# A first stage on the transposed input by chunks, and twelve query units moved to the first attention items

## The diff under test

- The input is no longer read as `x`. The first stage loads `xT`, the transposed copy in chunks of 416 tokens that the kernel already used for the residual (1664 KB a chunk, two buffers; chunk 0 in four pieces). Transposes, their copies and the row of gains go away.
- Per chunk, ScalarE squares all of `xbuf` (`sq`). For chunk 0 eight fp32 matmuls with a matrix of 1/1024 sum over channels; for the other four GpSimd first adds the eight blocks to one (`tree`), and one fp32 matmul does the rest (`ms`). Ln and Exp follow on ScalarE, and VectorE writes `hT` with eight `scalar_tensor_tensor` of 128x416 (`ht`). The work of chunk c+1 is laid between the units of chunk c; the first key unit of a chunk waits for `hT` block by block.
- `qb` takes two units at once: two mean matmuls into banks 5 and 6, one Ln and one Exp of 128x832.
- Weight block 0 is loaded at once, the other seven of the ring behind the third quarter of chunk 0. The order of first use is now k, k, q, q, v, v.
- The twelve query units of query blocks 4 to 7 and chunks 2 to 4 leave the first stage. They run, one unit at a time (`ra`, `rb`), as filler beside the first 14 attention items, mixed evenly with the pool group. Their four weight blocks are loaded a second time.

```diff
...
+SQUARES = ((1, 0, 0, 0), (1, 1, 0, 1), (2, 0, 1, 0), (2, 1, 1, 1), (3, 0, 1, 5), (3, 1, 2, 0), (4, 0, 2, 4), (4, 1, 2, 5))
+MEANS = ((0, 4), (1, 3), (2, 2), (3, 1))
...
     def unit(typ, i, c):
         step("qa", typ, i, c, banks=[bk.rot(0, 5)], blocks=[(typ, i, 0)])
-        flush()
         waiting.append((typ, i, c))
-
-    def flush():
-        while waiting:
-            step("qb", *waiting.pop(), banks=[bk.use(5)])
-
-    def turn():
-        nt[0] += 1
-        return bk.use(6 + nt[0] % 2)
-
-    def xb(t):
-        step("xb", t, banks=[turn()])
+        if len(waiting) == 3:
+            step("qb", waiting.pop(0), waiting.pop(0))
...
-    step("gain", banks=[bk.use(0), bk.use(1)])
-    step("xa", 0)
-    for t in NEW_TILES[0]:
-        if t < 3:
-            step("xa", t + 1)
-        xb(t)
-        if t < 3:
-            values(t)
+            step("v", t, sq, banks=[bk.use(7)], blocks=[("v", 0, 0), ("v", 1, 0)])
+
+    def mean(c):
+        step("ms", c, banks=[bk.use(7)])
+
+    def norms(c, ks):
+        for k in ks:
+            step("ht", c, k)
+
+    for p in range(4):
+        step("sq", 0, p)
+    mean(0)
+    norms(0, range(8))
...
+            for cs, p, cw, nw in SQUARES:
+                if (cw, nw) == (c, n):
+                    step("sq", cs, p)
+                    if p == 1:
+                        step("tree", cs)
+            if (c, n) in MEANS:
+                mean(c + 1)
+            n0 = (3, 2, 2, 2, 1)[c]
+            if 0 <= n - n0 < len(TILES[c]):
+                values(TILES[c][n - n0])
+            if (c, n) in NORMS:
+                norms(c + 1, NORMS[c, n])
+        if c == 1:
+            step("setup", banks=[bk.use(7)])
...
     step("toeplitz")
     for i in range(4, 8):
-        for c in range(NCH):
+        for c in range(EARLY):
             unit("q", i, c)
-    flush()
+    step("qb", waiting.pop(0), waiting.pop(0))
...
+    def query_parts():
+
+        its = [(i, c) for c in range(EARLY, NCH) for i in range(4, 8)]
+        for k in range(len(its) + 1):
+            if k < len(its):
+                yield "ra", its[k]
+            if k:
+                yield "rb", its[k - 1]
+
+    def first_step(kind, a):
+        if kind == "ra":
+            nra[0] += 1
+            step(kind, *a, banks=[bk.use(4 + nra[0] % 2)], blocks=[("q", a[0], 1)])
+            return True
+        if kind == "rb":
+            step(kind, *a, banks=[bk.rot(6, 2)])
+            return True
+        return pool_step(kind, a, lambda: bk.rot(6, 2))
+
+    nra = [0]
...
+    first = sorted([((k + 0.5) / len(qs), 0, p) for k, p in enumerate(qs)] + [((k + 0.5) / len(ps), 1, p) for k, p in enumerate(ps)], key=lambda e: e[0:2])
+    first = [p for _, _, p in first]
...
+        def x_load(e, c):
+            for p in range(2):
+                e.dma_start(out=xbuf[:, c % 2, 4 * p:4 * p + 4, :].rearrange("p k c -> p (k c)"), in_=xT[2 * c + p]).then_inc(x_in[2 * (c % 2) + p], 16)
...
+            load(0)
+
+            e.wait_ge(x0_in[2], 16)
+            for i in range(1, RING):
...
+                if kind == "tree":
+
+                    c, = a
+                    n = 4 * (c - 1)
+                    e.wait_ge(xsq_done, 4 + 2 * (c - 1) + 1)
+                    e.tensor_tensor(out=sqf[:, 0:2, :], in0=sqf[:, 0:2, :], in1=sqf[:, 2:4, :], op=ALU.add).then_inc(tree, 1)
+                    e.wait_ge(xsq_done, 4 + 2 * (c - 1) + 2)
+                    e.tensor_tensor(out=sqf[:, 4:6, :], in0=sqf[:, 4:6, :], in1=sqf[:, 6:8, :], op=ALU.add).then_inc(tree, 1)
+                    e.tensor_tensor(out=sqf[:, 0:2, :], in0=sqf[:, 0:2, :], in1=sqf[:, 4:6, :], op=ALU.add).then_inc(tree, 1)
+                    e.tensor_tensor(out=sqf[:, 0, :], in0=sqf[:, 0, :], in1=sqf[:, 1, :], op=ALU.add).then_inc(tree, 1)
...
+                if kind == "sq":
+                    c, p = a
+                    if c == 0:
+                        ks = slice(2 * p, 2 * p + 2)
+                        e.wait_ge(x0_in[p], 16)
+                    else:
+                        ks = slice(4 * p, 4 * p + 4)
+
+                        e.wait_ge(*full(("ms", c - 1)))
+                        e.wait_ge(x_in[2 * (c % 2) + p], 16 * ((c + 1) // 2))
+                    e.activation(out=sqf[:, ks, :], in_=xbuf[:, c % 2, ks, :], func=AF.Square).then_inc(xsq_done, 1)
+                elif kind == "ms":
+                    c, = a
+                    b, u = banks[0]
+                    e.wait_ge(filled[b], u)
+                    if c >= 2:
+                        e.wait_ge(h_done, 8 * (c - 1))
+                    e.activation(out=rsx[:, c % 2, :], in_=pb[b][:, 0:CH], func=AF.Ln, bias=EPS).then_inc(emptied[b], 1)
+                    e.wait_ge(emptied[b], u)
+                    e.activation(out=rsx[:, c % 2, :], in_=rsx[:, c % 2, :], func=AF.Exp, scale=-0.5).then_inc(rx_done, 1)
...
-                    i = units.index(a) + 1
-                    e.wait_ge(filled[b], u)
-                    if i > 4:
-                        e.wait_ge(*gone(("qa",) + units[i - 5]))
-                    e.activation(out=rst[:, i % 4, :], in_=pb[b][:, 0:CH], func=AF.Ln, bias=EPS).then_inc(emptied[b], 1)
-                    e.wait_ge(emptied[b], u)
-                    e.activation(out=rst[:, i % 4, :], in_=rst[:, i % 4, :], func=AF.Exp, scale=-0.5).then_inc(rs_done, 1)
+                    n = units.index(a[0]) // 2 + 1
+                    e.wait_ge(mean_full, n)
+                    if n > 2:
+                        e.wait_ge(*gone(("qa",) + units[2 * n - 6]))
+                        e.wait_ge(*gone(("qa",) + units[2 * n - 5]))
+                    e.activation(out=rst[:, n % 2, :, :], in_=pb56[:, :, 0:CH], func=AF.Ln, bias=EPS).then_inc(mean_gone, 1)
+                    e.wait_ge(mean_gone, n)
+                    e.activation(out=rst[:, n % 2, :, :], in_=rst[:, n % 2, :, :], func=AF.Exp, scale=-0.5).then_inc(rs_done, 1)
...
+                elif kind == "ra":
+                    b, u = banks[0]
+                    n = later_q.index(a) + 1
+                    e.wait_ge(filled[b], u)
+                    if n == 1:
+
+                        e.wait_ge(pu_mix, NG_GATES * NCH)
+                    if n > 2:
+                        e.wait_ge(*full(("rb",) + later_q[n - 3]))
+                    e.activation(out=sq2[:, n % 2, :], in_=pb[b][:, 0:CH], func=AF.Square).then_inc(sq2_done, 1)
+                elif kind == "rb":
+                    b, u = banks[0]
+                    n = later_q.index(a) + 1
+                    e.wait_ge(filled[b], u)
+                    if n > 2:
+                        e.wait_ge(*gone(("ra",) + later_q[n - 3]))
+                    e.activation(out=xrx[:, n % 2, :], in_=pb[b][:, 0:CH], func=AF.Ln, bias=EPS).then_inc(emptied[b], 1)
+                    e.wait_ge(emptied[b], u)
+                    e.activation(out=xrx[:, n % 2, :], in_=xrx[:, n % 2, :], func=AF.Exp, scale=-0.5).then_inc(rs2_done, 1)
...
-                    e.scalar_tensor_tensor(out=hp[0:n, t % 4, :], in0=xbuf[0:n, t % XS, :], scalar=st[0:n, t, 2:3], in1=gain_bc[0:n, :], op0=ALU.mult, op1=ALU.mult).then_inc(hp_done, 1)
-                elif kind == "xb":
-                    t, = a
-                    n = 128 if t < NT else 32
-                    b, u = banks[0]
-                    e.wait_ge(filled[b], u)
-                    e.tensor_copy(out=hT[:, :, tile_cols(t)], in_=pb[b][:, :].bitcast(BF16).rearrange("p (k c) -> p k c", k=8)[:, :, 0:n]).then_inc(emptied[b], 1)
+                if kind == "ht":
+                    c, k = a
+                    if c == 0 and k == 0:
+                        e.wait_ge(par_in, 16)
+                    e.wait_ge(rx_done, c + 1)
+                    e.scalar_tensor_tensor(out=hT[:, k, cols(c)], in0=xbuf[:, c % 2, k, :], scalar=gain8[:, k:k + 1], in1=rsx[:, c % 2, :], op0=ALU.mult, op1=ALU.mult).then_inc(h_done, 1)
...
+                    if first:
+
+                        e.wait_ge(h_done, 8 * c + kc + 1)
                     ins = e.matmul(pb[b][:, 0:CH], lhsT=wb[:, kc, :], rhs=src[:, kc, cols(c)], start=(kc == 0), stop=(kc == 7))
...
+                if kind == "ms":
+                    c, = a
+                    b, u = banks[0]
+                    if u > 1:
+                        e.wait_ge(emptied[b], u - 1)
+                    if c == 0:
+                        e.wait_ge(ones_done, 2)
+                        for k in range(8):
+                            e.wait_ge(xsq_done, k // 2 + 1)
+                            ins = e.matmul(pb[b][:, 0:CH], lhsT=ones_f, rhs=sqf[:, k, :], start=(k == 0), stop=(k == 7))
+                    else:
+                        e.wait_ge(tree, 4 * c)
+                        ins = e.matmul(pb[b][:, 0:CH], lhsT=ones_f, rhs=sqf[:, 0, :], start=True, stop=True)
+                    ins.then_inc(filled[b], 1)
...
```

(69 more changed lines are left out.)

168 lines of the change are left out of this document (62 added, 106 removed).

## The program it belongs to

```python
def rmsnorm(x, gain):
    return x * rsqrt(mean(x * x, axis=-1) + EPS) * gain

h = rmsnorm(x, norm_gain)
q, k, v, ag, pu, pg, ma, mp = split(h @ w_in)      # 1024, 256, 256, 1024, 1024, 1024, 1024, 1024
q, k = rmsnorm(q per head, q_gain), rmsnorm(k per head, k_gain)        # 16 and 4 heads of 64
attn_o = sliding-window attention with sinks and relative bias (window 128, chunks of 64)
pool_o = (trailing means over 2, 4, 8, 16 tokens of pu, minus pu) @ pool_w * pool_scale
a = (attn_o * silu(ag)) @ w_attn_br
p = (pool_o * silu(pg)) @ w_pool_br
y = x + (sigmoid(ma) * a + sigmoid(mp) * p) @ w_out
# also returned: the newest normalised keys, values and pool inputs
```

## The kernel as it stood

| | |
|---|---|
| time, median of 3 | 742.08 us (740.98 to 792.31) |
| the profiled execution | 742.84 us |
| its span on the slowest core | 741.3 us |
| spans of the 8 cores | 730.9 to 741.3 us |
| TensorE busy | 666.0 us (90%) |
| ScalarE busy | 337.9 us (46%) |
| VectorE busy | 296.9 us (40%) |
| GpSimd busy | 171.3 us (23%) |
| projection matmuls from `hT` | 2000, 382.3 us busy |
| mean granted TensorE clock | 0.972 |

### Its profile

One profiled execution on the slowest core, in us unless ns is written; L12 is line 12 of the kernel. 1 busy time (PEld: TensorE's weight loads), 2 busy tenths in 40 slices (PEclk: granted clock), 3 DMA queues, 4 the chain that ended last, 5 costly groups with the idle time before them and its releaser, 6 DMA issues.

```text
span 741.3 us, 12247 instructions; the slowest of 8 cores (730.9 to 741.3 us)
## 1 busy us (share of the span) xinstructions
PE 666.0 (90%) x3868; PEld 349.8 (47%) x3868; DVE 296.9 (40%) x466; ACT 337.9 (46%) x596; POOL 171.3 (23%) x233
## 2 busy tenths in 40 slices
PE   4778787999999999986777999999986999999998
PEld 2444444555555555542322444444443555555554
DVE  2465543330003355445778344544642211221243
ACT  4376744883333333356776775767531111111100
POOL 3000001000007867230010123222310332233310
PEclk9999978999999999998999999999998999999999
DMA  8968847112120213130012343544587455443373
GB/s 202 243 185 100 118 113 118 30 29 43 30 43 15 41 18 58 15 57 1 1 22 75 58 72 57 73 73 71 87 191 206 97 122 136 105 104 57 58 184 149
DMA packets 36270, 64.08 MB, mean 86 GB/s; under 512 B 3665, under 2 KB 18193, under 8 KB 36210
## 3 DMA queue, kind: packets, MB, share of 16 engines
q0 software_dynamic: 17552, 31.27, 27.6%
q1 hardware_dynamic: 18656, 32.05, 16.1%
q10 hardware_dynamic: 2, 0.00, 0.0%
HBM read 82.39 MB, written 12.64 MB: 128 GB/s over the span
## 4 chain that ended last, share of the span: by engine, by line
PE 66%; ACT 10%; issue 8%; DMA 7%; POOL 4%; DVE 4%; ACTq 0%; SPq 0%; DVEq 0%; POOLq 0%
PE psum L965 56%; DMA ring<-wts 3%; ACT ga L699 2%; PE psum L1044 2%; ACT arena L729 2%; PE psum L1070 2%; PE psum L1074 2%; PE psum L1021 2%; ACT ga L674 2%; DMA yT<-xrx 1%; ACT ga L701 1%; PE psum L1060 1%; DMA yT<-pw_sb 1%; POOL arena L634 1%; POOL arena L638 1%
## 5 line engine op out<-in xcount | busy, mean ns | idle before, releaser
L965 PE MATMUL psum<-hT,ring 128*128 128x416 bf16 x2000 | 382.3, 346 | 13.4 <-DVE hT L810 5.0
L965 PEld LDWEIGHTS psum<-hT,ring 128*128 128x128 bf16 x2000 | 195.0, 99 | 178.8 <-issue 35.8
L585 POOL DMA_DIRECT2D ring<-wts x116 | 63.3, 548 | 321.1 <-PE psum L965 308.4
L729 ACT ACTIVATE arena<-psum 128x1024 bf16<-128x1024 f32 (+1 forms) x70 | 65.2, 932 | 27.9 <-PE psum L1044 25.6
L788 ACT ACTIVATE arena<-psum 128x416 bf16<-128x416 f32 x48 | 24.8, 517 | 111.7 <-PE psum L965 111.6
L933 DVE SCALAR_TENSOR_TENSOR arena<-arena,psum 128x416 f32<-128x416 bf16 x48 | 28.2, 588 | 105.1 <-PE psum L965 105.1
L863 DVE TENSOR_TENSOR arena<-arena 128x1024 bf16<-128x1024 bf16 (+1 forms) x70 | 46.3, 666 | 53.3 <-ACT arena L729 38.9
L965 PE MATMUL psum<-ga,ring 128*128 128x416 bf16 x320 | 64.3, 345 | 0.0
L965 PE MATMUL psum<-gp,ring 128*128 128x416 bf16 x320 | 63.0, 340 | 0.0
L965 PE MATMUL psum<-qm,ring 128*128 128x416 bf16 x320 | 58.1, 339 | 4.3 <-DVE xrx L947 1.9
L891 DVE TENSOR_TENSOR arena<-arena 128x860 f32<-128x860 f32 (+1 forms) x20 | 21.4, 1072 | 74.0 <-ACT arena L753 67.4
(11 more groups left out here) (84 smaller groups left out, 632.8 us busy)
## 6 DMA issues: line engine op xcount, KB each, us to landing
ring<-wts POOLq DMA_DIRECT2D x116, 256.0 KB, 4.7
gp<-x SPq DMA_DIRECT2D x16, 512.0 KB, 14.1
yT<-arena SPq DMA_DIRECT2D x28, 208.0 KB, 1.9
arena<-xT SPq DMA_DIRECT2D x6, 832.0 KB, 4.3
scr<-ga SPq DMA_DIRECT2D x1, 3072.0 KB, 33.6
arena<-scr SPq DMA_DIRECT2D x4, 512.0 KB, 7.8
pw_sb<-xT SPq DMA_DIRECT2D x6, 208.0 KB, 4.5
xrx<-xT SPq DMA_DIRECT2D x6, 208.0 KB, 4.4
```

Source lines behind the costliest of these rows:

```text
L585: e.dma_start(out=ring[:, i % RING, :], in_=wts[STORED.index((typ, j))]).then_inc(w_in[i % RING], 16)
L729: e.activation(out=praw[0:nk, n % 2, :, 0:4 * nq], in_=pb01[0:nk, :, 0:4 * nq], func=AF.Exp, scale=0.125).then_inc(sc_gone, 1)
L965: ins = e.matmul(pb[b][:, 0:CH], lhsT=wb[:, kc, :], rhs=src[:, kc, cols(c)], start=(kc == 0), stop=(kc == 7))
```

## Forecast, written ahead of the run

ScalarE was taken to set the pace where only query units run, and TensorE and ScalarE to become nearly full in the first items; 742 - 55 (first stage) + 20 (first items) = 707 us, range 695 to 723 us.

## Measured

Change in run time: +5.4%.

The changed kernel takes 782.81 us (781.83 to 785.02) against 742.08 us for the kernel before: a ratio of 1.0541 by the means, 95% interval 1.049 to 1.0593. It is slower by about 40 us, where the prediction had it 35 us faster.

What follows compares the result with a forecast made beforehand.

Steps and rivals of the forecast that it cites:

- The first stage: forecast 107 us: First stage, ending near 162 us before: predicted to take 107 us, 55 us less, of which the moved units are 19.
- a start of 21 us: First stage: about 16 us until chunk 0 has landed and been squared and summed, 5 us for the first key projection.
- 6 us for all waits: First stage: some 6 us of waits for weights and at chunk borders.
- 80 us of work: First stage after its start: 37 more units at 1.6 us (59 us), value projections 17 us, means 4 us.
- a line for the mean matmuls, 4 us: First stage: the means were put at 4 us in the sum of 107 us.
- The moved units: forecast 19 us saved and 20 us paid: Twelve query units: 19 us off the first stage, about 20 us onto the first items, both engines nearly full.
- The rival: Moved units between score Exps add 40 us, first stage gains only 35: 747 us; within 2% had chance 0.05.
- late loads in the first stage: Part of the rival: late weight and chunk loads hold the first stage to a gain of 35 us.
- the gates and the merge: Later parts of the kernel: gates, pool groups and merge were predicted to stay as they are.

## Looking back

### Why the prediction was wrong

The change makes the kernel about 40 us slower, and the main cause is that both of its parts put TensorE behind chains through the other engines. Three such chains were taken out together: GpSimd's additions were left out, the bank of a moved unit was emptied early, and the value projections were put ahead of a wait. With the rest of the change kept, the time fell from 782.8 to 746.8 us, against 741.8 us before. (Without the additions the kernel takes its means from an eighth of the squares, so this is a measurement and not a kernel to use.)

**The first stage: forecast 107 us, measured 160.** The forecast added up TensorE's work (38 units at 1.6 us, values, means), a start of 21 us up to the end of the first unit, and 6 us for all waits. The start held to about 1 us. The step that failed is the rest: from 21 us on the forecast had 80 us of work and 6 us of waits, and on the slowest core, whose stage ended at 157.7 us, TensorE was busy 96.9 us and idle 39.8 us. So the waits were too small by 34 us and the work by 17 us; the mean granted clock there was 0.87. The stage ends at 160.4 us with 38 units, where the old one ended at 156.7 with 50. With all 50 units in the new stage it ended at 179 to 184 us, so the new stage is 22 to 27 us worse than the old for the same units. The pieces that were isolated:

- GpSimd's additions of the eight blocks of squares: 15.5 us of the stage (144.9 us without them, and 16.4 us less on the span). The forecast had a line for the mean matmuls, 4 us (they were busy 5.5), and none for what feeds them. A chunk needs three additions of 128x832 at 1.95 us and one of 128x416 at 1.07, in a row, and TensorE stood 8.5 us behind them; without them 2.6 us. Beside them VectorE, which writes the normalised input from two SBUF operands, slowed from 0.647 us a block to as much as 2.33, and TensorE's wait for these blocks was 14.7 us, without the additions 8.0. In the worst place five blocks took 8.68 us: the first began ahead of GpSimd, and then one was finished for each of the four additions. The Trainium skill, page "SBUF — State Buffer", section "SBUF: two separate sides", says that a VectorE operation with two SBUF inputs and a GpSimd operation that reads SBUF share a port pair, that whichever starts first holds it for its whole instruction, and that the other is blocked. The trace agrees in the main: the first projection got these blocks at intervals of 2.24 us, one for each addition, scalings with an operand in PSUM were not slowed, and 0.646 us a block returned when the additions were left out. The interval is somewhat less than 1.95 and 0.65 us, which the two take alone, together.
- Values and means share one PSUM bank, and VectorE emptied it only after it had waited for Ln and Exp of a pair of units. TensorE stood 8.8 us there. With the value projections put ahead of that step the wait was 3.5 us, and the stage 5.4 us shorter; part of the gain turned into a longer wait for the normalised blocks.
- What stays without these two, 139.0 us for 38 units, is no better than the old stage with 38 (137.5 us). So leaving out 136 transposes (12.4 us, and 13.8 us of waits ahead of them) bought nothing by itself. The traces show what came in their place. In the new stage TensorE was busy 106.3 of 139.1 us, in the old one with 38 units 101.2 of 137.5 us: the fp32 matmuls that sum over the channels took 11.5 us, and the mean granted clock was 0.90 against 0.95 (on the slowest core 0.74 and 0.79 in stretches that had 1.00 before the change). The idle time was 32.8 against 36.3 us. On the slowest core it was 13.1 us for normalised blocks, 8.1 us for the squares at the start, 6.8 us for the bank of values and means, and 5.4 us for weights. Against the forecast this stage is 32 us over. From 21 us on TensorE was busy 95.5 us where the forecast had 80, and idle 22.6 us where it had 6. What of this hangs on the clock, on the merged Ln and Exp or on the new order of weights was not tried.

**The moved units: forecast 19 us saved and 20 us paid, measured 19 saved and 36 paid (34 on the old first stage).** With the units moved on the old first stage alone, the stage ended 19.2 us earlier and the stretch from bias table to merge went from 81.3 to 115.6 us; the kernel took 758.7 us against 741.1. The step that failed is that the units would fill idle time of ScalarE and TensorE until both were nearly full. TensorE's idle time grew instead, from 22.6 to 28.9 us in the stretch. A moved unit keeps its bank through Square, mean matmul, Ln, Exp and scaling, there are two such banks, and on the ordered TensorE the projection two units later, with every score matmul behind it, waits for that chain. With the bank emptied early the stretch took 101.3 us instead of 117.0. Of these 15.7 us about half were idle time; the other half were the same matmuls at a mean granted clock of 0.92 instead of 0.86. What is left is 20 us over before, the number that was forecast, but not for its reason: TensorE was busy 22.4 us longer and still idle 19.8 of 101.4 us. That the two numbers agree is in part luck.

**The rival.** The sentence for the other side had the mechanism half right (the moved units' chain between the scores, 40 us more, which came out at 36; and late loads in the first stage) and put it at 747 us, which is within 2% of before and had a chance of 5%. A slower kernel by over 2%, which came, was given 2%. The loads of weights were a minor matter in the first stage, 2.4 us of waits.

**What held.** Where only units run, two of them take about 3.2 us as before; the gates and the merge did not change by more than 2 or 3 us.

### What to carry to other kernels

Before counting TensorE's work as the price of a stage, follow for each of its waits the whole way back: who frees the bank, behind what in that engine's order, and who feeds the operand. A filler unit in an ordered stream must hold its PSUM bank only as long as its own step; where a reduction through three engines follows, copy it out first, which here cost one VectorE pass of 0.65 us a unit and gave back 15.7 us over twelve units. Work put on an idle GpSimd is not free when VectorE reads two SBUF operands at that time. And when work is taken off TensorE, count what comes in its place: here 11.5 us of fp32 matmuls for 12.4 us of transposes.

### What the runs showed of the hardware that was not expected

- A `scalar_tensor_tensor` of 128x416 with two SBUF inputs took 0.642 to 2.332 us, depending on whether GpSimd was adding; without the additions all 40 took 0.641 to 0.652 us (core 0). GpSimd's addition of 128x832 in fp32 went the other way from 1.95 to 2.38 us. The 38 scalings with one operand in PSUM took 0.640 to 0.652 us, beside GpSimd and without it.
- TensorE's granted clock fell while TensorE waited. With one matmul in every 2.24 us, for the slowed blocks from 95.6 us on, it was 1.00 up to 97.5 us, 0.62 in the next 2 us and then 0.50, the lower of its two levels, past 107 us. A lone matmul of 128x416 took 0.34 us before and 0.51 us after the fall, and the next eight in a row 2.77 instead of 1.42 us, so the wait cost more than itself.
- The busy share of a 20 us stretch alone does not tell the clock. In the new first stage stretches with 16.3, 13.1, 11.9 and 15.1 us busy had 0.76 to 0.82, but one with 12.2 us had 0.93 and one with 13.3 us had 1.00. Before the change 15.4 us busy had 1.00 and 17.3 us had 0.83.
